# Two gates in two pairs of PSUM banks, one pair left for the projections

**Profile.** The page is one execution under the profiler, slowest core; times in us unless marked ns, Lnnn a source line. Parts: engine busy times, 40 slices in busy tenths (PEclk is TensorE's granted clock), DMA queues, the critical chain, the costliest instruction groups (busy, mean ns, idle before and its releaser), DMA issues.

```text
span 2037.0 us, 30455 instructions; the slowest of 8 cores (2025.0 to 2037.0 us)
## 1 busy us (share of the span) xinstructions
PE 1906.2 (94%) x11658; PEld 1157.6 (57%) x11732; DVE 1060.2 (52%) x1206; ACT 758.6 (37%) x871; POOL 113.7 (6%) x196
## 2 busy tenths in 40 slices
PE   1769999898998999999999999999999999999997
PEld 0434545454555666666666656565565655656666
DVE  4437788888773111111356454545635456355547
ACT  4258877766884001111122322231221322313233
POOL 0000000000000000000000000000000000000035
PEclk9977899999998999999999999999999999999998
DMA  9975764324534334333646434343353432534404
GB/s 252 216 215 158 143 148 124 63 37 80 92 63 110 63 73 94 75 71 63 145 94 108 83 63 83 69 87 74 63 93 74 83 71 54 104 72 74 83 1 166
DMA packets 41710, 197.84 MB, mean 97 GB/s; under 512 B 3936, under 2 KB 18528, under 8 KB 20832
## 3 DMA queue, kind: packets, MB, share of 16 engines
q0 software_dynamic: 19008, 136.85, 37.4%
q1 hardware_dynamic: 22560, 59.05, 8.9%
HBM read 324.33 MB, written 8.39 MB: 163 GB/s over the span
## 4 chain that ended last, share of the span: by engine, by line
PE 76%; DVE 11%; ACT 5%; DMA 4%; issue 3%; SPq 1%; DVEq 0%; ACTq 0%; POOLq 0%; POOL 0%
PE ps L595 29%; PE ps L372 16%; PE ps L615 12%; PE ps L548 6%; PE ps L442 5%; PE ps L410 4%; DMA xt<-xw 3%; DVE xc L990 2%; PE ps L642 2%; DVE rr L1068 2%; DMA xm<-xmT 1%; DVE ii L1061 1%; DVE ab L970 1%; DVE ii L1057 1%; DVE sb_c L936 1%
## 5 line engine op out<-in xcount | busy, mean ns | idle before, releaser
L595 PE MATMUL ps<-h2T,slab 128*128 128x342 bf16 x4128 | 600.6, 307 | 0.0
L595 PEld LDWEIGHTS ps<-h2T,slab 128*128 128x128 bf16 x4128 | 399.9, 97 | 200.5 <-issue 2.9
L410 PE MATMUL ps<-hT,slab 128*128 128x342 bf16 (+1 forms) x1456 | 241.0, 323 | 21.8 <-DMA slab<-w_inp 7.1
L615 PE MATMUL ps<-gated,slab 128*128 128x512 bf16 x1125 | 247.2, 379 | 1.4
L372 PE MATMUL ps<-hT,slab 128*128 128x342 bf16 x1536 | 230.5, 308 | 0.0
L1186 DVE TENSOR_TENSOR xr<-ps,xr 128x1024 f32<-128x1024 f32 x144 | 172.2, 1220 | 98.1 <-PE ps L615 98.1
L1153 DVE SCALAR_TENSOR_TENSOR acv<-upv,par_s,acv 128x1024 f32<-128x1024 f32 x88 | 112.8, 1281 | 196.1 <-ACT acv L877 196.1
L410 PEld LDWEIGHTS ps<-hT,slab 128*128 128x128 bf16 x1456 | 147.5, 102 | 114.3 <-issue 31.6
L372 PEld LDWEIGHTS ps<-hT,slab 128*128 128x128 bf16 x1536 | 149.5, 97 | 75.8
L615 PEld LDWEIGHTS ps<-gated,slab 128*128 128x128 bf16 x1152 | 112.7, 98 | 134.7
L442 PE MATMUL ps<-xT,wlx 128*128 128x512 bf16 x749 | 179.7, 400 | 2.1 <-DMA xT<-xpT 0.5
(11 more groups left out here) (134 smaller groups left out, 1836.9 us busy)
## 6 DMA issues: line engine op xcount, KB each, us to landing
slab<-w_up POOLq DMA_DIRECT2D x44, 1024.0 KB, 8.1
slab<-w_inp POOLq DMA_DIRECT2D x36, 1024.0 KB, 9.6
xt<-xw SPq DMA_DIRECT2D x24, 1024.0 KB, 13.7
slab<-w_dn POOLq DMA_DIRECT2D x22, 1024.0 KB, 8.8
xT<-xpT POOLq DMA_DIRECT2D x12, 1024.0 KB, 18.9
xm<-xmT SPq DMA_DIRECT2D x16, 514.0 KB, 15.2
xs<-xmT SPq DMA_DIRECT2D x48, 171.0 KB, 3.4
wst<-w_lx SPq DMA_DIRECT2D x8, 1024.0 KB, 16.8
```

What stands on the lines that cost most here:

```text
L410: last = pe.matmul(ps[:, bk, 0:c1 - c0], lhsT=wv[:, k, w0:w0 + 128], rhs=hT[:, k, c0:c1], start=(k == 0), stop=(k == KC - 1))
L595: last = pe.matmul(ps[:, 3 * wi + g, 0:GW], lhsT=wv[:, k, wi * 128:wi * 128 + 128], rhs=h2T[:, g, k, :], start=(k == 0), stop=(k == KC - 1))
L615: last = pe.matmul(ps[:, d0 + nb, :], lhsT=wd[cl // 2][:, cl % 2, m * 128:(m + 1) * 128], rhs=gated[H % 2][:, cl, nb * 512:(nb + 1) * 512] ...
```

**Starting point.**

- time, median of 3 runs: 2032.48 us (2031.37 to 2034.25)
- the profiled execution: its time, and the span of its slowest core: 2038.54 us, 2037.0 us
- busy, share of the span: TensorE, VectorE, ScalarE: 94%, 52%, 37%
- busy from 300 to 400 us of 100 us: TensorE, VectorE, ScalarE: 92.31, 84.30, 78.73 us
- busy from 550 to 600 us of 50 us: TensorE, VectorE, ScalarE: 49.73, 36.80, 43.73 us
- granted TensorE clock, 100 to 200, 200 to 300, 300 to 400 us: 0.75, 0.86, 1.00

**Computes.**

```python
p = h @ w_in
xc = causal_dwconv(lru_x, lru_conv_w) + lru_conv_b          # 4 taps
r = sigmoid(xc @ blockdiag(w_a) + b_a)                      # gate "ga"
i = sigmoid(xc @ blockdiag(w_x) + b_x)                      # gate "gx"
log_a = -LRU_C * softplus(-lam) * r
a = exp(log_a); u = sqrt(1 - exp(2 * log_a)) * (i * xc)
h_t = a_t * h_{t-1} + u_t                                   # scan along the sequence
y_lru = (gelu(lru_gate) * h) @ lru_w_out
y_sc = (sc_b * causal_dwconv(sc_c * sc_v, sc_conv_w)) @ sc_w_out
```

**Patch.** The two gates' matmuls of a unit now follow each other, the first into banks 2 and 3, the second into banks 4 and 5; all pieces of the unit come behind them. All projections but that of unit 1 (banks 4, 5) use banks 0 and 1, so each waits until the one before it has been taken out. The first gate waits for the tanh of the first gate of the unit before, the second for that of the second; in unit 0 the second gate waits until projection 1 is out of banks 4 and 5.

```diff
@@ result_order
     for i in range(NU):
-        order.append((("ga", i), ()))
-        order += [piece(p) for p in PLAN[i][0]]
-        order.append((("gx", i), ()))
-        order += [piece(p) for p in PLAN[i][1]]
+        order += [(("ga", i), ()), (("gx", i), ())]
+        order += [piece(p) for p in PLAN[i][0] + PLAN[i][1]]
@@ lx_bank
-            return 2 * (i % 2)
+            return 4 if i == 1 else 0
@@ lx_project
                 elif i == 1:
-                    pe.wait_ge(scc_out, 3)
-                    pe.wait_ge(cv_done, 1)
-                elif i < NPRE + 2:
-                    pe.wait_ge(lx_scaled, i - 1)
+                    pe.wait_ge(cv_done, 2)
+                elif i < NPRE + 1:
+                    pe.wait_ge(lx_scaled, i)
                 else:
-                    pe.wait_ge(lx_copied, i - 1 - NPRE)
+                    pe.wait_ge(lx_copied, i - NPRE)
@@ gate_matmul
-                    last = pe.matmul(ps[:, 4 + g, :], lhsT=(gwa, gwx)[which][:, i % 8, :],
+                    last = pe.matmul(ps[:, 2 + 2 * which + g, :], lhsT=(gwa, gwx)[which][:, i % 8, :],
@@ tensor_program
                 if i >= 1:
+                    pe.wait_ge(tanh_done, 2 * i - 1)
+                gate_matmul(i, 0)
+                if i >= 1:
                     pe.wait_ge(tanh_done, 2 * i)
                 else:
-                    pe.wait_ge(cv_done, 2)
-                gate_matmul(i, 0)
-                for p in PLAN[i][0]:
-                    piece(p)
-                pe.wait_ge(tanh_done, 2 * i + 1)
+                    pe.wait_ge(lx_scaled, 2)
                 gate_matmul(i, 1)
-                for p in PLAN[i][1]:
+                for p in PLAN[i][0] + PLAN[i][1]:
                     piece(p)
@@ gate_tanh
-                act.activation(out=v2(dst[:, :]), in_=ps[:, 4:6, :], func=AF.Tanh,
+                act.activation(out=v2(dst[:, :]), in_=ps[:, 2 + 2 * which:4 + 2 * which, :], func=AF.Tanh,
```

**After the run.** Change in run time: +0.38%.

The kernel became slower: 2041.41 us, the median of five runs (2037.33 to 2042.48), against 2033.16 us for the kernel before in the same rounds; the ratio is 1.0038 with a 95% interval of 1.0025 to 1.0051.

The account below looks back on a forecast made before the run. The prediction took TensorE and VectorE as bounding the recurrence in turns, then a chain through TensorE and ScalarE. Terms -2.1, -1.5, +1.2 and under 1 us were summed to some -2 to -3 us: 2029.8 us, range 2023 to 2037 us.

Parts of the forecast that it names:

- in the middle the single pair costs nothing: Middle units: projection i+2 waiting for projection i+1 costs nothing; the scaling ends at 340.56 us, the projection starts at 346.15 us.
- strongest way to a slower result: Units with long VectorE work release the single pair late; perhaps fifteen projections start 0.4 us late, time near 2038 us.
- there TensorE will only wait elsewhere: Where VectorE sets the pace, most of the removed 9.3 us of second-gate waits only moves; 1 to 2 us counted.
- The last unit's gain: Last unit: second gate ahead of the gelu piece lets ScalarE read at 622.3 us, about 2.1 us off the path.
- The small terms: Added costs: about 1.2 us for the second gate in unit 0, and under 1 us for later pieces.
- The second gate's wait in unit 0: Unit 0: second gate waits for the scaling from 148.10 to 149.31 us, about 1.2 us lost.
- Pieces that come one gate later: First piece of each unit comes some 0.4 us later; VectorE may feel it in a few units, under 1 us.
- The 1 to 2 us counted for TensorE's removed waits: Recurrence: of 9.3 us of second-gate waits for ScalarE's read, 1 to 2 us gained, entered as -1.5 us.

**Why the prediction was wrong.**

A unit is one channel tile in one window of the recurrence; pieces are the groups of 16 matmuls of other branches that TensorE does within a unit; the single pair is PSUM banks 0 and 1, which after the change hold all but one of the projections.

The prediction was 2029.8 us, a gain of 2 to 3 us, with a range of 2023 to 2037 us; the time was 2041.41 us, 8.25 us over the kernel before. (Its terms, -2.1, -1.5, +1.2 and up to +1 us, add up to a gain of 1.4 to 2.4 us.) Of the 8.25 us, 5.05 us were lost from unit 9 on, by two causes of about 2.9 us each and some small terms; some 3 us ahead of unit 9 stay open.

**The main cause: two of the change's parts each leave TensorE idle in one long stretch.** One pair of banks for the projections makes those of units 22 and 23, which have no pieces ahead of them, wait 2.1 and 4.8 us for the pair to be read; the two units took 26.90 instead of 24.02 us, with the single pair put into the old kernel alone just as with the whole change. And the gates back to back turn the 1.9 and 1.2 us of idle time in unit 12 into one stretch of 3.43 us; behind it the granted clock fell to the half level on all eight cores, and the unit took 21.09 instead of 18.24 us. With these two undone inside the changed kernel (a wait added that splits the one stretch, and two spare banks for one projection) the ratio to the kernel before went from 1.0038 to 0.9989 (0.9963 to 1.0015), and the stretch from unit 9 to the last product from 346.18 to 339.93 us. The spare banks do more than undo: units 22 and 23 took 22.59 us with them, less than the 24.02 us before.

**The step "in the middle the single pair costs nothing" failed.** It was put at 0 and cost 2.88 us in units 22 and 23. The step read one unit, unit 12, where pieces stand ahead of the next projection, and took it for all units. In units 22 and 23 nothing stands there. It could have been read: in unit 23 of core 0 the old kernel began the projection at 492.85 us, while the copy that now has to come first ran until 494.98 us. The prediction's strongest way to a slower result named units with long VectorE work, 0.4 us in some fifteen units; the loss was in two units without pieces.

**The step "there TensorE will only wait elsewhere" was right, but it was priced as a gain of 1 to 2 us, and in unit 12 it cost 2.85 us.** The second gates' waits for the first gate's banks (9.3 us on core 6, which the prediction read, and 18.2 to 22.6 us on cores 0 to 3) did go elsewhere, in unit 12 to the third piece, released at the same point of the unit in both kernels (10.4 us after the gates' input `xcb` began to be written). What the step left out is that the form of idle time counts. With the same 3.43 to 3.44 us of idle time, cores of one run took 18.37, 20.04 or 21.29 us for unit 12 as their granted clock was 1.00, 0.91 or 0.84. A wait added in front of the second piece brought the unit to 18.37 us, and so did 20 useless matmuls in the idle stretch. The Trainium skill, page "TensorE: Matmul & The Clock Gate", section "HAM oscillation — how this bites in real kernels", describes waits between groups of matmuls that send the clock to its lower level, so that the next group starts slow. This trace agrees: where the clock fell, the 16 matmuls of 343 columns behind the stretch took up to 4.75 us, and 2.49 us where it did not. The profile before showed the cost already: the gelu piece of the last unit, which the prediction quotes, took 4.72 us for 16 matmuls behind 3.57 us of idle time, at a granted clock of 0.50, while 16 matmuls of the same form took 2.48 us in unit 12.

**The last unit's gain was right in kind.** It was forecast at 2.1 us, from the second gate no longer standing behind a gelu piece; the stretch from the last unit to the last product went from 22.66 to 21.02 us, 1.64 us.

**The small terms were right too, as far as the runs show them.** The second gate's wait in unit 0 was forecast at 1.2 us and took 1.47 us; what of it reached the time is not shown. Pieces that come one gate later were forecast to be felt in a few units, under 1 us: units 11 and 18 grew by 0.31 and 0.43 us, and did not with the single pair alone.

**The 1 to 2 us counted for TensorE's removed waits did not come.** What units 1 and 2 may have won had gone by unit 9, which began at 290.1 us after the change (mean of 8 cores) and at 287.2 us before (mean of cores 0 to 3 alone). These some 3 us are the remainder of the 8.25, and their cause stays open. Unit 8 may account for part: 19.64 instead of 17.96 us, with one idle stretch of 3.0 us where there were 0.6 and 2.3, and with 17.96 us again where useless matmuls filled the stretch. But with the old order and its two stretches unit 8 also took 19.5 to 19.6 us on four of eight cores in one run and on three of eight in another. With the old order put back in units 0 to 8 the ratio was 1.0026 (1.0016 to 1.0037), which overlaps 1.0038; with the old order everywhere and the single pair alone unit 9 began at 289.9 us, and its start varies by 4 us or more between cores of one kernel.

**What to carry to other kernels.**

Before halving a buffer, look at the place with the least work between the read of the old tile and the write of the next, not at a typical one; here two units out of 32 decided. The Trainium skill comes to buffers from the trace's side: page "Perfetto Trace Analysis", section "Optimization Strategy", holds that a gap that repeats can mean too little room for the next tile. This trace agrees in that two more banks for one projection took units 22 and 23 from 26.90 to 22.59 us, though here the gap stood in two units only. And an idle time of TensorE that is off the critical path is free only as long as the clock stays up: in unit 12, removing an early wait whose successor did not move cost 2.85 us.

**What the runs showed that was not expected.**

A wait or useless work added to the program shortened a unit by 2.7 us (21.09 to 18.37 us). The same idle stretch of 3.43 to 3.45 us brought the half clock on all eight cores of one run, on five of eight in another and on six of eight in a third, so a unit's length can differ by up to 2.9 us between cores (18.37 to 21.29 us) with no difference in waits.
